# High and low token halves as one 512-column moving operand in the up-projections, and the merge with tokens as rows

**Trace summary.** The page is one execution under the profiler, slowest core; times in us unless marked ns, Lnnn a source line. Parts: engine busy times, 40 slices in busy tenths (PEclk is TensorE's granted clock), DMA queues, the critical chain, the costliest instruction groups (busy, mean ns, idle before and its releaser), DMA issues.

```text
span 2748.9 us, 47705 instructions
## 1 busy us (share of the span) xinstructions
PE 2672.2 (97%) x18608; PEld 2498.8 (91%) x18608; DVE 1869.3 (68%) x2106; ACT 1255.4 (46%) x1563; POOL 80.8 (3%) x172
## 2 busy tenths in 40 slices
PE   7999999999999999999999989998989999999998
PEld 6999998999998888998899879997889898898997
DVE  5675647777778877776577658999665555555554
ACT  6544436433344445554344456446554334344342
POOL 1000000000010000000000000000000000000000
PEclk9999999999999998999999999999999999999999
DMA  5543436888989875776677644442545665656654
GB/s 185 176 119 97 131 100 208 302 301 286 321 312 319 284 251 200 262 238 220 194 263 236 225 147 142 141 141 76 183 149 185 195 184 186 190 182 192 188 185 153
DMA packets 269377, 553.17 MB, mean 201 GB/s; under 512 B 17025, under 2 KB 54962, under 8 KB 267954
## 3 DMA queue, kind: packets, MB, share of 16 engines
q1 hardware_dynamic: 249698, 442.06, 49.9%
q0 software_dynamic: 18720, 102.77, 11.1%
q10 hardware_dynamic: 816, 6.29, 0.6%
HBM read 548.96 MB, written 2.10 MB: 200 GB/s over the span
## 4 chain that ended last, share of the span: by engine, by line
PE 83%; DVE 11%; ACT 2%; issue 2%; DMA 1%; POOL 0%; POOLq 0%; DVEq 0%; ACTq 0%
PE sums L575 76%; DVE cv L1582 5%; PE small L1434 3%; DVE w_lo L536 3%; DMA mod_raw<-in_mod_w_dram 1%; DVE mod_acc L1124 1%; PE small L1136 1%; ACT w_hi L528 1%; PE sums L1170 0%; PE small L695 0%; PE small L1447 0%; PE small L1441 0%; PE small L656 0%; PE small L1207 0%; PE sums L1164 0%
## 5 line engine op out<-in xcount | busy, mean ns | idle before, releaser
L536 DVE TENSOR_TENSOR w_lo<-raw,w_hi 128x1024 fp32r<-128x1024 f32 x838 | 1019.7, 1223 | 762.7 <-ACT w_hi L528 759.9
L528 ACT ACTIVATE w_hi<-raw 128x1024 fp32r<-128x1024 f32 x838 | 885.1, 1059 | 1375.1 <-PE sums L575 1299.2
L575 PE MATMUL sums<-x_hi,w_hi 128*128 128x256 f32 x4112 | 1179.8, 287 | 12.0 <-issue 5.4
L575 PE MATMUL sums<-x_lo,w_hi 128*128 128x256 f32 x4112 | 1170.1, 285 | 0.0
L575 PE MATMUL sums<-x_hi,w_lo 128*128 128x256 f32 x4112 | 1169.8, 284 | 0.0
L575 PEld LDWEIGHTS sums<-x_hi,w_hi 128*128 128x128 f32 x4112 | 796.1, 194 | 18.3 <-issue 12.0
L575 PEld LDWEIGHTS sums<-x_lo,w_hi 128*128 128x128 f32 x4112 | 796.5, 194 | 1.6 <-issue 1.2
L575 PEld LDWEIGHTS sums<-x_hi,w_lo 128*128 128x128 f32 x4112 | 795.8, 194 | 0.0
L575 PE MATMUL sums<-w_hi,y_hi 128*128 128x512 f32 x928 | 364.9, 393 | 6.8 <-issue 6.6
L575 PE MATMUL sums<-w_lo,y_hi 128*128 128x512 f32 x928 | 363.3, 392 | 0.0
L575 PE MATMUL sums<-w_hi,y_lo 128*128 128x512 f32 x928 | 363.3, 391 | 0.0
(11 more groups left out here) (349 smaller groups left out, 1934.8 us busy)
## 6 DMA issues: line engine op xcount, KB each, us to landing
raw<-in_mlp_w_dram SPq DMA_DIRECT2D x256, 512.0 KB, 4.0
raw<-in_w_in_dram SPq DMA_DIRECT2D x198, 512.0 KB, 4.2
mod_raw<-in_mod_w_dram POOLq DMA_DIRECT2D x128, 768.0 KB, 5.4
raw<-in_w_up_dram SPq DMA_DIRECT2D x128, 512.0 KB, 4.0
raw<-in_w_down_dram SPq DMA_DIRECT2D x64, 512.0 KB, 4.5
raw<-in_conv_w_in_dram SPq DMA_DIRECT2D x128, 256.0 KB, 3.2
raw<-in_w_o_dram SPq DMA_DIRECT2D x32, 512.0 KB, 5.9
raw<-in_conv_w_out_dram SPq DMA_DIRECT2D x32, 512.0 KB, 3.9
```

What stands on the lines that cost most here:

```text
L528: act.activation(w_hi[:, s.slot(k), :], raw[:, s.slot(k), :], ACT.Copy).then_inc(hi_ready, 1)
L536: dve.tensor_tensor(w_lo[:, s.slot(k), :], raw[:, s.slot(k), :], w_hi[:, s.slot(k), :].bitcast(F32), ALU.subtract).then_inc(lo_ready, 1)
L575: mm = pe.matmul(o, l, r, start=first and i == 0, stop=end and i == 2, skip_group_check=True)
```

**Starting point.**

- median of 3 runs: 2754.44 us (2752.89 to 2760.27)
- the profiled execution's own time: 2750.5 us
- its span: 2748.9 us
- TensorE matmul busy: 2672.2 us, 97%
- TensorE weight load busy: 2498.8 us, 91%
- VectorE busy: 1869.3 us, 68%
- ScalarE busy: 1255.4 us, 46%
- mean granted TensorE clock: 0.984 of full speed
- HBM: 200 GB/s over the span

**Reference program.**

```python
# merge of the three branches b, then w_o
m = sum(sigmoid(xn @ w_gate[b]) * (y[b] @ w_br[b]) for b in range(3))
h = h + m @ w_o
# feed-forward of the first block: taps over time on each half, then a gate
u = causal_dwconv(rmsnorm(h, norm_ffn) @ w_up, ffn_conv)      # three taps
g, v = split(u)
h = h + (silu(g) * v) @ w_down
# MLP of the second block
u = jnp.square(jax.nn.relu(hn @ mlp_w1))
x = x + (1.0 + g2) * (u @ mlp_w2)
# conditioning vector, made beside all this
mod = silu(c) @ mod_w + mod_b
```

**Modification.** The high and low halves of the tokens lie side by side in one tile, so that a 512-column operand holds both. In the up-projections of the feed-forward and of the MLP one matmul takes the high weights against both, and a second one the low weights against the high tokens; the sums of the two column halves lie apart in four PSUM banks, ScalarE copies one half out and VectorE adds the other. In the feed-forward this is done ahead of the taps, and ScalarE scales the newest tap from the added sum in SBUF. The squared ReLU of the MLP goes to VectorE. The merge uses the other form (tokens stationary), and its sum is turned by eight transposes on TensorE during the next chunk; ScalarE writes the high half from PSUM, VectorE the low half. The down-projections take their PSUM banks by fours too.

```diff
-        x_hi = sb("x_hi", [P, KT, T], F32R)
-        x_lo = sb("x_lo", [P, KT, T], F32R)
+        x_two = sb("x_two", [P, KT, 2, T], F32R)
+        x_hi, x_lo = x_two[:, :, 0, :], x_two[:, :, 1, :]
...
+        def multiply_two(pe, s, bank, before=None):
+
+            pe.wait_ge(bank_read[s.pair], s.reads())
+            to = four(bank)
+            for k in range(s.size):
...
+                pe.wait_ge(lo_ready, s.units(k + 1))
+                for t in range(UK):
+                    kt = k * UK + t
+                    both = x_two[:, kt, :, :].rearrange("p a t -> p (a t)")
+                    for b in range(CH // P):
+                        c = slice(t * CH + b * P, t * CH + (b + 1) * P)
+                        pe.matmul(to[:, b, :], w_hi[:, s.slot(k), c], both, start=kt == 0, stop=False,
+                                  skip_group_check=True)
+                        mm = pe.matmul(to[:, b, 0:T], w_lo[:, s.slot(k), c], x_two[:, kt, 0, :], start=False,
+                                       stop=kt == KT - 1, skip_group_check=True)
+                mm.then_inc(unit_used, 1)
...
# ScalarE, merge
+            def keep_merged(c, n):
+
+                act.wait_ge(merge_turned, n)
+                act.activation(m_hi[:, c, :], turned_merged, ACT.Copy).then_inc(merge_hi, 1)
...
# ScalarE, feed-forward
-            def last_tap(s, to, f, i, m):
-
+            def newest_tap(s, to, f, i, m):
+
+                act.activation(pad2[:, :, FF_TAPS - 1:], cross_half(m), ACT.Copy).then_inc(ff_cross, 1)
+                act.wait_ge(bank_read[s.pair], s.reads(1))
                 for b in range(4):
                     w = parm_at("ffn_conv", at(2 * FF // P * (FF_TAPS - 1) + FF // P * m + b, (f, KT), (i, 4)))
-                    act.activation(to[:, b, :], chunk_sums(s)[:, b, :], ACT.Copy, scale=w)
+                    ins = act.activation(to[:, b, :], pad2[:, b, FF_TAPS - 1:], ACT.Copy, scale=w)
+                ins.then_inc(ff_newest, 1)
...
-                    act.activation(pad2[:, :, FF_TAPS - 1:], chunk_sums(s), ACT.Copy).then_inc(bank_read[s.pair], 1)
...
# ScalarE, MLP
-                        act.activation(ml_r[:, :, :], chunk_sums(s), ACT.Relu).then_inc(bank_read[s.pair], 1)
+                        act.activation(ml_r[:, :, :], cross_half(m), ACT.Copy).then_inc(ml_cross, 1)
...
# VectorE, feed-forward
             def up_taps(s, to, f, i, m):
 
+                dve.wait_ge(ff_cross, at(m + 1, (f, 8), (i, 2)))
+                dve.tensor_tensor(pad2[:, :, FF_TAPS - 1:], main_half(m), pad2[:, :, FF_TAPS - 1:],
+                                  ALU.add).then_inc(bank_read[s.pair], 1)
                 dve.wait_ge(bank_read[s.pair], s.reads(1))
+                dve.wait_ge(ff_newest, at(m + 1, (f, 8), (i, 2)))
...
# VectorE, MLP
+                        dve.tensor_tensor(ml_r[:, :, :], main_half(m), ml_r[:, :, :], ALU.add).then_inc(bank_read[s.pair], 1)
                         dve.wait_ge(bank_read[s.pair], s.reads(1))
-                        own.step(dve.tensor_tensor(ml_r[:, :, :], ml_r[:, :, :], ml_r[:, :, :], ALU.mult))
+                        own.step(dve.scalar_tensor_tensor(out=ml_r[:, :, :], in0=ml_r[:, :, :], scalar=0.0,
+                                                          in1=ml_r[:, :, :], op0=ALU.max, op1=ALU.mult))
...
# TensorE, merge
+            def turn_merged(i):
+
+                pe.wait_ge(merge_sum, i + 1)
+                for b in range(4):
+                    for t in range(TT):
+                        ins = pe.transpose(small[:, b // 2, (b % 2) * T + t * P:(b % 2) * T + (t + 1) * P],
+                                           gates[:, 0, t, b * P:(b + 1) * P], ident[:, :])
+                ins.then_inc(merge_turned, 1)
...
-                    multiply(pe, spot("merge", m, L), x_hi, x_lo, True, beside=beside)
+                    multiply(pe, spot("merge", m, L), x_hi, x_lo, False,
+                             before=merge_before(i - 1) if i and m == 0 else None, beside=beside)
...
-                    multiply(pe, spot("merge", m, L), y_hi, y_lo, True, k0=k0)
+                    multiply(pe, spot("merge", m, L), y_hi, y_lo, False, k0=k0)
...
# TensorE, feed-forward and MLP
-                        multiply(pe, spot("ffn_up", m, L, (i, 16, 2)), x_hi, x_lo, True)
+                        multiply_two(pe, spot("ffn_up", m, L, (i, 16, 2)), m)
...
-                    multiply(pe, spot("mlp_up", m, L, (i, 16, 2)), x_hi, x_lo, True)
+                    multiply_two(pe, spot("mlp_up", m, L, (i, 16, 2)), m)
```

More of the change, by code:

```diff
@@ L355, in build_program @@
                 ml_t = sb("ml_t", [P, TT, CH], scope=s1)
+        gates = gate[:, :, :, :].rearrange("p m b t -> p m (b t)").rearrange("p m (a n) -> p m a n", n=CH)
         mem_v = gate[:, 0, :, :].rearrange("p (a b) t -> p a b t", b=2)
@@ L443, in build_program @@
         st_weight = sem("st_weight")
+        merge_sum = sem("merge_sum")
+        merge_turned = sem("merge_turned")
+        merge_hi = sem("merge_hi")
         merged = sem("merged")
@@ L447, in build_program @@
         silu_done = sem("silu_done")
+        ff_cross = sem("ff_cross")
+        ff_newest = sem("ff_newest")
         ff_split = sem("ff_split")
@@ L486, in build_program @@
         cv_split = sem("cv_split")
+        ml_cross = sem("ml_cross")
         ml_split = sem("ml_split")
@@ L513, in load_chunk @@
                              src).then_inc(raw_loaded[s.slot(k)], 16)
+        turned_merged = small[:, 0:2, :].rearrange("p a n -> p (a n)").rearrange("p (b t) -> p b t", t=T)
         def halves_loaded(act, s, k):
@@ L546, in ahead, with multiply @@
             return SLOTS, s.size + (0 if last else SLOTS)
-        def multiply(pe, s, a_hi, a_lo, turned, width=CH, k0=0, before=None, beside=None):
+        def multiply(pe, s, a_hi, a_lo, turned, width=CH, k0=0, before=None, beside=None, to=None):
             if s.chunk >= 2:
@@ L569, in multiply @@
                         else:
-                            o = sums[:, s.pair, b, 0:width]
+                            o = sums[:, s.pair, b, 0:width] if to is None else to[:, b, 0:width]
                             ah, al = a_hi[:, k0 + kt, b * P:(b + 1) * P], a_lo[:, k0 + kt, b * P:(b + 1) * P]
@@ L578, in multiply, with four, down_sums, cross_half @@
                     beside.unit()
+        def four(bank):
+            if bank == 0:
+                return sums[:, :, :, :].rearrange("p a b n -> p (a b) n")
+            return small[:, :, :]
+        def down_sums(i, m):
+            return four(i)[:, 2 * m:2 * m + 2, :]
+        def multiply_two(pe, s, bank, before=None):
+            pe.wait_ge(bank_read[s.pair], s.reads())
+            to = four(bank)
+            for k in range(s.size):
+                if before is not None:
+                    before(k * UK, (k + 1) * UK)
+                pe.wait_ge(lo_ready, s.units(k + 1))
[9 more added lines that the diff above has]
+                mm.then_inc(unit_used, 1)
+        def cross_half(bank):
+            return four(bank)[:, :, T:]
+        def main_half(bank):
+            return four(bank)[:, :, 0:T]
         def load_glu(sp, c):
@@ L1130, in build_program @@
         mod_spare = sums[:, spot("cross_out", 2).pair, 0, 0:MOD_B]
+        mod_ffn = sums[:, 1, 0, 0:MOD_B]
         def mod_sum(pe, used, to=small[:, 3, 0:MOD_B]):
@@ L1847, in merge @@
                     s = spot("merge", m, L)
-                    round_units(act, s, *ahead(s), beside)
+                    round_units(act, s, SLOTS, SLOTS + 3, beside)
+                    if m == 0 and not isinstance(i, int):
+                        keep_merged(bass.ds(i * 4 - 4, 4), at(0, (i, 1)))
+                    round_units(act, s, SLOTS + 3, s.size + SLOTS, beside)
                     finished(s)
-                    act.activation(gate[:, m, :, :], chunk_sums(s), ACT.Sigmoid).then_inc(bank_read[s.pair], 1)
+                    act.activation(gates[:, m, :, :], sums[:, s.pair, :, :], ACT.Sigmoid).then_inc(bank_read[s.pair], 1)
                 if beside is not None:
@@ L1865, in _ @@
                 s = spot("mix_out", c % 2, (c // 2, 16, 2))
-                round_units(act, s, *ahead(s), beside)
+                round_units(act, s, SLOTS, SLOTS + 3, beside)
+                if c == 0:
+                    keep_merged(slice(12, 16), 4)
+                round_units(act, s, SLOTS + 3, s.size + SLOTS, beside)
             beside.rest()
@@ L1922, in _ @@
                     finished(s)
-                    last_tap(s, ff_g, f, i, 0)
-                    act.activation(pad2[:, :, FF_TAPS - 1:], chunk_sums(s), ACT.Copy).then_inc(bank_read[s.pair], 1)
+                    newest_tap(s, ff_g, f, i, 0)
                     s = spot("ffn_up", 1, L, (i, 16, 2))
@@ L1930, in _ @@
                     finished(s)
-                    last_tap(s, ff_v, f, i, 1)
-                    act.activation(pad2[:, :, FF_TAPS - 1:], chunk_sums(s), ACT.Copy).then_inc(bank_read[s.pair], 1)
```

(87 more changed lines are left out.)

**Estimate beforehand.** TensorE's stream of matmuls was taken to set the time. Savings of 24 us (up-projections) and 11 (merge), gross about 35, less 3 for the feed-forward and 2 for DMA, left about 30: 2724 us, range 2711 to 2741.

**Effect.** The kernel needs nearly the same time, 0.36% less.

The changed kernel takes 2743.0 us (median of 6), the kernel before 2754.4 us (median of 6): a ratio of 0.9964, with an interval of 0.9949 to 0.9979. So it is faster by about 11 us, where 30 were forecast, and 2 us above the range. The profiled execution took 2740.5 us with a span of 2738.8 us.

What follows compares the result with a forecast made beforehand.

Steps and rivals of the forecast that it cites:

- The merge: Merge, four passes: 1,536 fewer matmuls save 18 us, less 7 for transposes, leaving 11; 2 us allowed for DMA at about 320 GB/s.
- The transposes: Merge: eight transposes come into each pass, like the eight that take 1.81 us, so 7 us goes back.
- The up-projections' matmuls: Feed-forward and MLP up-projections: 64 pairs in each of 32 chunks shrink from three matmuls to two, saving 24 us.
- The feed-forward's chain: End of feed-forward gate chunks: VectorE's addition and ScalarE's scalings delay the next weights, 0.4 us in eight chunks, 3 us.
- The way to the other side: VectorE limits sixteen feed-forward chunks, about 2 us each; merge waits 10 us for DMA; mixed widths save nothing: 2765 us; slower 0.06.

**Why the prediction was wrong in size.**

The direction was right, the size was not: 30 us were forecast and 11 came (2754.4 to 2743.0 us, ratio 0.9964). The main cause is that the merge's saving on TensorE went into waits for DMA: 9 us were forecast there and 0.2 came. Of the other 10 us, 5 are the up-projections' matmuls, which saved 19 us and not 24, some 3.5 the feed-forward's stops, which cost 6.5 us and not 3, and 2 were lost just behind the merge.

- **The merge, forecast 11 us less 2 for DMA: gained 0.2 us. This step failed.** It took the mean of a pass, 306 GB/s at a DMA share of 0.87, for the load, and 320 for within reach. But 14 of a pass's 16 conditioning loads fall into its first 24 of 32 weight units, and there the kernel before already drew up to 353 GB/s at a share of 0.97. TensorE at its new speed would ask there for 8 weight units and 5 conditioning units, 8.1 MB, in 21.8 us, 372 GB/s; 332 to 349 came. VectorE's waits for conditioning loads rose from 2.3 to 39 us in three passes, and ScalarE waited 109 us for weights, where it had only waited for TensorE. TensorE, without a wait before, stopped for 5.5 us: 4.8 until VectorE, running late, had read a PSUM bank, and 0.7 for low halves of the weights. With these loads halved TensorE had no such wait, and the changed merge ended 13.7 us ahead of the old merge under the same cut, which ended where it did with full loads. The 0.2 us is one pair of executions: a second trace of the same merge, in the kernel with the matmuls grouped by width, had its three looped passes at 292.9 us instead of 285.5, against 288.9 before the change. With the units spread evenly the matmuls ran at their full 0.2268 us, but the last unit then came too late for the conditioning sum, and the kernel took 0.2% more than the one before.
- **The transposes, forecast 7 us: mis-sized, to the good.** Eight took 0.87 us, not 1.81, so four passes pay 3.5 us. The row of 1.81 us had run at a granted clock of 0.50, the lower of TensorE's two levels (1.2 and 2.4 GHz); the merge's ran between matmuls at 1.00.
- **The up-projections' matmuls, forecast 24 us: mis-sized.** The forecast took a pair of widths as 0.2275 + 0.120 us, 0.347. In the traced execution the first MLP pass and about half of the feed-forward had that (0.3467); the rest of the feed-forward and the other three MLP passes had 0.3533, against 0.360 for the three matmuls before. That makes some 1,250 pairs at 0.0067 and 800 at 0.0133, 19 us in all. Matmuls grouped by width came to 0.351 and 2740.2 us, so the alternation is not the reason; what adds 0.007 us stays open. The traces show only that the value holds until TensorE is next held up.
- **The feed-forward's chain, forecast 3 us: the mechanism was right, the size too small.** VectorE's conditioning unit, its addition, ScalarE's scalings and the taps delay the next weights in each of eight chunks, forecast 0.4 us each. TensorE's waits were 4.4 us in all, and with the slower matmuls around each stop it lost 6.5. The MLP, forecast without such a wait, had none. Not foreseen was that weight slots freed late are refilled together: with the up-projections alone, a profiled execution had two weights landing after 10.5 us, and its second feed-forward half took 284.4 us against 275.7 before. With conditioning loads halved as well that half took 275.1 us, and the whole kernel 2736.5 instead of 2751.7.
- **Outside:** w_o and cross-attention took 2.1 us more, where nothing was forecast. The fourth set of transposes lies there (0.9 us), and a wait of TensorE until VectorE has taken up the sum of the conditioning vector (1.2 us); no run isolates either. The rest of the kernel gained 6.8 us, where the MLP's matmuls saved 8.5.
- **The way to the other side** was priced at 2765 us. Its own terms, 32 us for a late VectorE, 10 for DMA and nothing from the mixed widths, come to about 2785 with the merge's 11 taken off. Its part on DMA came true; VectorE was late in eight chunks and not sixteen.

The up-projections alone, with the merge as before, measured a ratio of 0.9987 (0.9972 to 1.0002) and the whole change 0.9964 (0.9949 to 0.9979), so by whole times the merge seems worth some 6 us, while from stage to stage it is worth 0.2. The late weights of the feed-forward, seen in the traced execution of the up-projections alone and not in that of the whole change, may lie between the two; in how many executions each kernel has them is open.

**What to carry to other kernels.**

A mean DMA share of 0.87 over a stage is not slack: look at the densest third, and divide its bytes by the time that the faster engine would take. When a matmul stage gets faster, ask which loads share an in-order engine with it, since one late load there delays all that the engine does behind it, reads of PSUM banks too. Before a price is taken from a row, read the granted clock of that row: eight transposes took 1.81 us at a clock of 0.50 and 0.87 us at 1.00. Time a mixed sequence of widths in place before multiplying a difference of 0.01 us by thousands.

**What the runs showed of the hardware.**

- The time from one matmul to the next is not a fixed sum of the two widths. 512 columns took 0.2267 us in a row of their kind and 256 took 0.120; a pair took 0.3467 or 0.3533 us or, grouped, 0.351. In the five traces with alternating pairs, the pair kept one of its two values from one hold-up of TensorE to the next. The Trainium skill, page "TensorE: Matmul & The Clock Gate", section "Back-to-back issue gap", gives the columns divided by 2.4, plus 2.5, in ns, for the gap of an isolated matmul, some 216 ns for 512 columns; these runs, with a weight load for every matmul, show 227, and the measurement decides.
- Weights and conditioning weights together came at 322 to 355 GB/s in stretches of 23 to 65 us where the DMA share was 0.93 to 0.98.
- Waits of TensorE up to 4.9 us at the end of a merge pass were followed by conditioning sums of 4.3 to 5.3 us instead of 2.57, and a granted clock of 0.81 over the next 23 us.
